# Quarters for the last part's weights, and an even split of K, in an eight-core encoder block

**Profile.** The page is one execution under the profiler, slowest core; times in us unless marked ns, Lnnn a source line. Parts: engine busy times, 40 slices in busy tenths (PEclk is TensorE's granted clock), DMA queues, the critical chain, the costliest instruction groups (busy, mean ns, idle before and its releaser), DMA issues.

```text
span 1482.9 us, 23797 instructions; the slowest of 8 cores (1466.2 to 1482.9 us)
## 1 busy us (share of the span) xinstructions
PE 1359.3 (92%) x7880; PEld 670.9 (45%) x7880; DVE 788.8 (53%) x1183; ACT 600.9 (41%) x825; POOL 299.4 (20%) x236
## 2 busy tenths in 40 slices
PE   0959999999998998799899998979999999999995
PEld 0324444444554454355455554434444444444442
DVE  1434555454554564455455567666656666574533
ACT  2225555554553342233233342234444444544454
POOL 0100211111021322000000003343332424142320
PEclk9969999999999999899999999999999999999998
DMA  9834766765587757868853528756564737363531
GB/s 212 196 92 100 194 175 175 196 175 138 107 168 148 150 108 129 124 119 137 163 124 82 110 63 220 160 146 175 177 183 137 198 122 213 128 185 119 175 103 80
DMA packets 162502, 219.01 MB, mean 148 GB/s; under 512 B 50974, under 2 KB 99623, under 8 KB 161232
## 3 DMA queue, kind: packets, MB, share of 16 engines
q1 hardware_dynamic: 121312, 141.99, 35.0%
q0 software_dynamic: 28896, 41.68, 19.2%
q10 hardware_dynamic: 12176, 33.82, 7.1%
HBM read 208.19 MB, written 50.94 MB: 175 GB/s over the span
## 4 chain that ended last, share of the span: by engine, by line
PE 70%; DMA 13%; DVE 6%; issue 3%; SPq 3%; ACT 2%; POOL 0%; ACTq 0%; DVEq 0%; POOLq 0%
PE p_pj L836 10%; PE p_pj L844 7%; DMA o_scr<-s_odb 6%; PE p_st L996 6%; PE p_od L975 5%; PE p_pj L855 4%; PE p_st L836 4%; PE p_pj L852 3%; PE p_st L1007 3%; PE p_st L951 3%; PE p_pj L996 3%; PE p_st L1018 3%; PE p_od L996 3%; PE p_st L920 2%; DMA s_masks<-pd_scr 2%
## 5 line engine op out<-in xcount | busy, mean ns | idle before, releaser
L1148 ACT ACTIVATE s_psb<-p_st 128x1024 bf16<-128x1024 f32 x192 | 183.1, 987 | 294.6 <-PE p_st L951 173.7
L836 PE MATMUL p_pj<-s_ws,s_xnb 128*128 128x512 bf16 x720 | 170.4, 383 | 0.0
L844 PE MATMUL p_pj<-s_xnb,s_ws 128*128 128x320 bf16 (+3 forms) x1008 | 166.5, 315 | 0.0
L1384 DVE COPY s_odb<-p_od 128x1024 f32<-128x1024 f32 x96 | 117.2, 1220 | 39.8 <-DMA o_scr<-s_odb 35.6
L1612 POOL TENSOR_TENSOR s_o<-s_o,s_o 128x512 f32<-128x512 f32 x60 | 93.5, 1559 | 209.5 <-DMA s_o<-o_scr 204.9
L1375 DVE TENSOR_TENSOR s_pmb<-s_psb,s_masks 128x1024 bf16<-128x1024 bf16 x128 | 89.5, 699 | 85.5 <-ACT s_psb L1148 60.2
L1602 POOL TENSOR_TENSOR s_merged<-s_mg 128x512 bf16<-128x512 f32 x64 | 87.5, 1367 | 228.5 <-DVE s_mg L1427 228.5
L1570 POOL TENSOR_SCALAR s_ws<-s_stg,s_gain 128x512 bf16<-128x512 f32 x48 | 75.8, 1589 | 264.1 <-DMA s_stg<-w_in 264.1
L844 PEld LDWEIGHTS p_pj<-s_xnb,s_ws 128*128 128x128 bf16 x1008 | 92.4, 98 | 71.5 <-issue 1.6
L975 PE MATMUL p_od<-s_pmb,s_va 128*128 128x256 bf16 (+2 forms) x960 | 103.5, 250 | 13.6 <-DVE s_odb L1384 10.3
L1281 DVE TENSOR_TENSOR s_kb<-p_pj,s_rb 128x320 bf16<-128x320 f32 (+3 forms) x126 | 65.2, 528 | 74.8 <-PE p_pj L844 74.5
(11 more groups left out here) (195 smaller groups left out, 2041.5 us busy)
## 6 DMA issues: line engine op xcount, KB each, us to landing
o_scr<-s_odb SPq DMA_DIRECT2D x192, 128.0 KB, 3.8
s_o<-o_scr SPq DMA_DIRECT2D x90, 256.0 KB, 5.4
s_rowb<-x ACTq DMA_DIRECT2D x39, 512.0 KB, 10.4
s_xt<-x_nat SPq DMA_DIRECT2D x32, 512.0 KB, 6.5
s_xnb<-x_res POOLq DMA_DIRECT2D x12, 1280.0 KB, 14.3
s_xres<-x SPq DMA_DIRECT2D x28, 512.0 KB, 5.0
out<-s_xres SPq DMA_DIRECT2D x28, 512.0 KB, 3.1
s_stg<-w_in ACTq DMA_DIRECT2D x12, 1024.0 KB, 12.6
```

The source lines that it names most:

```text
L836: ins = PE.matmul(out, lhsT=xtokens(S, t, dc), rhs=w[:, 2, dc, :] if kind == "v" else wai[:, dc, :], start=(dc == 0), stop=(dc == 7))
L844: ins = PE.matmul(out[:, 0:n], lhsT=w[:, 0, dc, 128 * p:128 * p + 128], rhs=x[:, dc, c0:c0 + n], start=(dc == 0), stop=(dc == 7))
L1148: ACT.activation(out=psb[n % 2][:, :, 0:m], in_=st_of(u, half)[:, :, 0:m], func=AF.Exp, scale=0.125).then_inc(sem("exp"), 1)
L1384: DVE.tensor_copy(out=odb[u % 2][:, :, :], in_=od[:, :, :]).then_inc(sem("od"), 1)
```

**Timings so far.**

| | us |
|---|---|
| median of 3 runs | 1491.81 |
| lowest to highest | 1484.99 to 1504.38 |
| span of the profiled execution (slowest core) | 1482.9 |
| spans of its 8 cores | 1466.2 to 1482.9 |
| PE busy | 1359.3 (92%) |
| DVE busy | 788.8 (53%) |
| ACT busy | 600.9 (41%) |
| POOL busy | 299.4 (20%) |

**Computes.**

```python
def reference(x, norm_gain, w_in, b_gate, rel_bias, w_pool, pool_scale,
              w_proj_a, w_proj_b, w_out, final_gain):
    # x (4, 8192, 1024) float32; 3 head groups of 8 heads of 64; (window, dilation) = (128,1), (512,4), (2048,16)
    h = _rmsnorm(x, norm_gain[l])
    z = h @ w_in[l]
    a_in, a_gate, q, k, v, b_gp, g_logits = jnp.split(z, splits, axis=-1)
    y_a = (_multiscale_pool(a_in, w_pool[l], pool_scale[l]) * jax.nn.silu(a_gate)) @ w_proj_a[l]
    att = _dilated_attention(q.reshape(shp), k.reshape(shp), v.reshape(shp), rel_bias)
    y_b = (att * jax.nn.silu(b_gp)) @ w_proj_b[l]
    gates = jax.nn.sigmoid(g_logits.reshape(B, S, 2, D) + b_gate[l])
    merged = gates[:, :, 0] * y_a + gates[:, :, 1] * y_b
    x = x + merged @ w_out[l]
    return _rmsnorm(x, final_gain)
```

**Change tried.** Each of the ten matrices is loaded by four DMAs of 256 rows each. The quarters of `AG` are issued in slot 2 of the steps 9 to 12, and those of the seven others ahead of `WO` in slots 1 to 3 of the steps 13 to 22, one a slot. `GA0` is given the wait that `BG` has. In steps 8, 10, 12 and 14 K is projected as 288 and 288 columns, in step 0 as 320 and 320.

```diff
--- before.py
+++ after.py
@@ -59,7 +59,7 @@
         return ((0, 320), (320, 320))
     if not begins(S):
         return ((128, 512),)
-    return ((0, 512), (512, 128)) if S == 0 else ((64, 448), (512, 128))
+    return ((0, 320), (320, 320)) if S == 0 else ((64, 288), (352, 288))
 
 
 def stage(S, half):
@@ -496,10 +496,9 @@
     conv_at = {(g, n): (("cvD" if g == 0 else "cvP"), n + 1 + (6 if g == 2 else 0)) for g in range(3) for n in range(6)}
     CONV = {(1 + n, 1): (1, n) for n in range(6)}
     CONV.update({(8 + n, 1): (2, n) for n in range(6)})
-    LOADW = {(8, 2): "AG", (12, 1): "GA1", (13, 1): "GB0", (14, 1): "BG", (15, 1): "GA0", (16, 1): "GB1",
-             (17, 1): "PAB0", (18, 1): "PAB1"}
-    lw_need = {n: 16 for n in LAST_W}
-    lw_need["PAB0"] = lw_need["PAB1"] = 32
+    LOADW = {(9 + i, 2): ("AG", i) for i in range(4)}
+    LOADW.update({(13 + n // 3, 1 + n % 3): (("GA1", "GB0", "BG", "GA0", "GB1", "PAB0", "PAB1")[n // 4], n % 4) for n in range(28)})
+    lw_need = {n: 64 for n in LAST_W}
     sq_at = {t: n + 1 for n, (_, t) in enumerate(SQUARES)}
     batch_of = {S: b for b, S in STEP_OF.items()}
     rso_at = [16 * ((b in STEP_OF) + (b == 0) + (2 if b < 10 else 1)) for b in range(len(BATCH))]
@@ -1580,19 +1579,18 @@
             pool.wait_ge("tail", 2)
             POOL.tensor_copy(out=tail[64:128, :, 64:128], in_=masks[64:128, 16:24, 64:128]).then_inc(sem("tail"), 1)
 
-        def load_last(name):
+        def load_last(name, piece):
+
+            lo, rows = 2 * piece, slice(256 * piece, 256 * piece + 256)
             if name.startswith("PAB"):
-                half = int(name[3])
-                for br in range(2):
-                    src = (wpa_d, wpb_d)[br].ap()[:, 512 * half:512 * half + 512].rearrange("(kc p) c -> p kc c", p=128)
-                    POOL.dma_start(out=lw[name][:, 4 * br:4 * br + 4, :], in_=src).then_inc(sem(("lw", name)), 16)
-                return
-            if name.startswith("WO"):
-                src = wout_d.ap()[:, 512 * int(name[2]):512 * int(name[2]) + 512]
+                w, rows, cols = (wpa_d, wpb_d)[piece // 2], slice(256 * (piece % 2), 256 * (piece % 2) + 256), 512 * int(name[3])
+            elif name.startswith("WO"):
+                w, cols = wout_d, 512 * int(name[2])
             else:
-                col = {"AG": COL_AGATE, "BG": COL_BGP, "GA0": COL_G, "GA1": COL_G + 512, "GB0": COL_G + 1024, "GB1": COL_G + 1536}[name]
-                src = win_d.ap()[:, col:col + 512]
-            POOL.dma_start(out=lw[name][:, :, :], in_=src.rearrange("(kc p) c -> p kc c", p=128)).then_inc(sem(("lw", name)), 16)
+                w = win_d
+                cols = {"AG": COL_AGATE, "BG": COL_BGP, "GA0": COL_G, "GA1": COL_G + 512, "GB0": COL_G + 1024, "GB1": COL_G + 1536}[name]
+            POOL.dma_start(out=lw[name][:, lo:lo + 2, :],
+                           in_=w.ap()[rows, cols:cols + 512].rearrange("(kc p) c -> p kc c", p=128)).then_inc(sem(("lw", name)), 16)
 
         def merge(c, oc):
             m = 8 * c + oc
@@ -1631,8 +1629,10 @@
                 if (S, p) in CONV:
                     convert(*CONV[S, p])
                 if (S, p) in LOADW:
-                    name = LOADW[S, p]
-                    if name == "AG":
+                    name, piece = LOADW[S, p]
+                    if piece:
+                        pass
+                    elif name == "AG":
                         pool.wait_ge(*K.at["u", 7, 4])
                     elif name in ("GA1", "GB0"):
                         pool.wait_ge("sq", len(SQUARES))
@@ -1640,16 +1640,15 @@
                         pool.wait_ge(("rso", 11), rso_at[11])
                     elif name in ("GB1",):
                         pool.wait_ge(*K.at[last_use[15]])
-                    elif name in ("WO0", "WO1"):
-                        pool.wait_ge(*K.at[last_use[23]])
-                    elif name == "BG":
+                    elif name in ("BG", "GA0"):
                         pool.wait_ge("cvP", 12)
-                    load_last(name)
+                    load_last(name, piece)
         for p in range(4):
             group_sums(0, p)
         pool.wait_ge("bt", 4)
-        load_last("WO0")
-        load_last("WO1")
+        for name in ("WO0", "WO1"):
+            for piece in range(4):
+                load_last(name, piece)
         for c in range(8):
             for oc in range(8):
                 if c + 1 < 8 and oc >= 4:
```

**Forecast.** The prediction took TensorE to bound the middle steps. Savings of 5 us of K-split waits, 11 us of stalls behind transfers and 3 us of clock summed to 19 us, giving 1472 us, range 1456 to 1490.

**After the run.** Run time went down by 1.1%.

| | before | after |
|---|---|---|
| median, us | 1491.86 | 1474.22 |
| lowest to highest, us | 1484.99 to 1504.38 | 1467.24 to 1479.15 |
| span of the profiled execution, us | 1482.9 | 1475.2 |
| spans of its 8 cores, us | 1466.2 to 1482.9 | 1445.9 to 1475.2 |

The ratio is 0.9888, with a 95% interval of 0.9841 to 0.9935: 1.1% faster.

The account below looks back on a forecast made before the run.

Parts of the forecast that it names:

- shorter stalls behind transfers: Middle steps, 400 to 760 us: gaps of 3.60, 4.60, 7.79 and 3.94 us behind weight loads shrink, saving 11 us.
- 3 us of clock: Middle steps: TensorE's clock, fallen to 0.83 and 0.94 behind the gaps at a cost of 8.7 us, perhaps recovers 3 us.
- The wait in the K split: Q projection's 0.43 us wait for the first K tile's bank, 12 places, should vanish with 288 and 288: 5.2 us at least.
- Adding the terms up: Whole kernel: savings of 5, 11 and 3 us sum to 19 us, most on PE's chain, nothing given back later.
- The stalls at 457 and 580 us: Expected to go, as AG comes over four steps and step 12 issues one quarter only: 3.2 and 4.2 us saved.
- The stall at 620 us: TensorE's gap of 7.79 us, after VectorE waited 11.30 us for a spill, was to halve: 4 us saved.
- The stalls after 700 us: TensorE's gaps there remain as smaller ones, some in steps that had none; no saving was counted for them.
- The case that the prediction put against itself: Steps 18 to 22, full before: bursts of three quarters cause two or three stalls of 4 to 8 us, lower clock; 1495 us.
- Three quarters in one burst: A step's three quarters probably go out together behind the load of x: 0.75 MB a step, not 1 MB, over ten steps.

**Why the prediction was right, and which step of it missed.**

The prediction said 1472 us, 19 us less than before: 5 us for the even split of K, 11 us for shorter stalls behind transfers (3.2, 4.2 and 4 us for those at 457, 580 and 620 us), and 3 us of clock. Measured were 1474.2 us, 1.1% less than before. In what follows "mean core" is the span averaged over the eight cores and the runs, and the stages are those of the median core in one profiled execution of each kernel; a long gap or stall of TensorE is one of over 0.7 us. The mean core became 15.4 us shorter, over two series of the changed kernel.

The main cause that the runs show is in the steps 8 to 12 (about 405 to 553 us), which went from 148.7 to 142.9 us: 3.6 us of short waits for the first K tile's bank and 1.8 us of stalls behind the load of `AG` are both gone. No other stage has a change as steady over the cores: the steps 13 to 23 gained 3.3 us, 6.6 in a second profile, with cores 17 us apart. The two parts of the change have to be there together, which the prediction had not seen.

That the sum came out so near is in part luck. The terms it named measure about 9 of the 19 us: 5.1 us of short waits (3.6 in the steps 8 to 12 and 1.5 behind them), 2.8 us of long stalls (1.8 and 1.0) and perhaps 1.5 us of clock. The rest of the 15.4 us lies in stages that the prediction put at nothing, up to step 8 and in the last part, or in what one profile does not resolve. Up to step 8, six profiles of kernels that are the same there and have the even split took 399.7 to 404.7 us, so that the 4.9 us that the changed kernel gained there in its profile cannot be told from chance.

- **The wait in the K split.** It was said that the Q projection waits 0.43 us for VectorE to hand back the bank of 448 columns, and that the wait vanishes with 288. It did: of 3.6 us of such waits in the steps 8 to 12 none is left, and of 1.7 us behind them 0.2; a slot with the wait took 7.53 us, one without it 7.05. Its worth, 5 us, is confirmed where nothing else is in the way: with each quarter held back until TensorE had finished the slot before its own, the uneven split cost 6.9 us of mean core, 6.1 of them in these waits.
- **Adding the terms up** is the step that missed. The sum took the two terms as independent. With the even split alone the kernel took 0.9968 of the time before, with the quarters alone 1.0016, with both 0.9888 and, in a second series, 0.9896: in mean core 4.2 and 1.1 us less, but 15.4 less together. With the split alone the stalls of the steps 8 to 12 grew from 1.8 to 4.5 us: TensorE comes earlier to a wait for the spill of the attention output that ends no earlier while `AG`, one DMA of 1 MB, is in flight for up to 25.6 us. Putting only `AG` into quarters on top of the split brought the stage from 149.5 to 142.8 us, and the mean core 3.5 us down, with a standard error of 2.4. Of the surplus of 10 us (standard error about 3) this interplay explains 3.5 to 5: on the median core the split alone cost 0.8 us in this stage, the quarters alone gained 1.4 and both gained 5.8; by the mean over the cores the three are gains of 0.9, 1.7 and 6.1. The rest is spread over the start, the steps 13 to 23 and the last part, and stays open.
- **The stalls at 457 and 580 us**, said to go, went: on the eight cores TensorE is busy for 178.7 to 180.0 us of the 180 from 460 to 640 us, where it was for 163.1 to 173.0. In the steps 8 to 12 quartering would have done without the spreading: with the even split in place, four quarters of `AG` issued at once in the old slot left 0.4 us of long gaps.
- **The stall at 620 us** was to be halved; it went, with all long gaps of the steps 13 to 16 (8.1 us on the median core before).
- **The stalls after 700 us** are the term that was mis-sized. They were to remain as smaller ones, some in steps that had none, and were put at no cost. They remained, but not smaller: 7.29 us in step 17 and 4.87 us in step 21 on the slowest core, and over the steps 17 to 22 the median core has 10.6 us of long gaps where it had 4.6. So the gain at 580 and 620 us was mostly given back: over the steps 13 to 23 the long gaps sum to 12.1 us against 13.1 before, and all that is left of the 11 us is 2.8. Of the 3 us of clock hardly any can be seen: the mean granted clock of the two dies went from 0.976 and 0.977 to 0.977 and 0.978, which by an estimate is 0.001 x 1475 = 1.5 us. The case that the prediction put against itself, bursts of three quarters that stall steps which had been full, came about; it did not turn the sign, since the stalls before 640 us were gone.
- **Three quarters in one burst.** It was said that the three quarters of a step go out together behind the load of `x`; the timeline shows them within 2.2 us. That this matters was shown by pacing them 7 us apart: the long gaps fell from 12.1 to 2.4 us, the steps 13 to 23 from 330.5 to 317.4, and the whole to 0.9804 of before, at a higher DMA share. A burst alone is not enough, however: the steps 13 to 16 have the same bursts and no long gap, and the stalls stand in the steps 17, 19 and 21, where SyncE issues loads of its own ahead of a spill.

On the way in which a load of GpSimd delays a spill of SyncE, the Trainium skill, "DMA: Bandwidth & Descriptors", section "Queues, rings and completion order", says that the queues share the same DMA engines, each of which takes turns between them by packets. The traces agree in so far as being on another queue does not protect a spill: the longest between 550 and 860 us took 14.9 to 19.8 us to land, by core, with the quarters in bursts, and 11.9 to 16.4 with them paced; how the engines took turns no trace here shows.

**What to carry to other kernels.**

A gap that a transfer makes and a short wait ahead of it can be one term, not two: what is saved before a late spill may be waited out at the spill, so price them together, and try each part with the other in place. Loads that are moved to clear one stage arrive in another: ask there, too, what they will meet, here the loads of SyncE's queue. Loads placed one a slot in the program of an engine with nothing to wait for still leave in a burst; if they are to be spread, tie each to the progress of the engine that must not be stalled. For effects under 1% on eight cores, the mean over the cores and the accounts by stage tell what the slowest core's time cannot.

**What the runs showed of the hardware.**

- One DMA of 1 MB (`AG`, cast on the way) took 14.0 to 25.6 us to land by core, with the even split of K alone; of the same bytes as four DMAs, issued within 2.9 us, the slowest took 9.9 to 18.0 us, and TensorE was stalled for 0.4 us instead of 4.5 in the steps 8 to 12 of the median core. For the seven matrices after it, quartered in the same way, no such gain showed: 9.0 us of long gaps against 10.1.
- The time to issue a DMA is not constant: the two halves of a spill took 4.50 us to issue behind other loads on SyncE's queue, where others took 1.25, and two loads that spread one row over all partitions took from 3.1 to 8.4 us, by core, over all the kernels, paced or not.
- In the paced kernel the one long stall that is left in the steps 13 to 22 stands on exactly the four cores on which those two loads took 5.6 us or more to issue; in its twin with the uneven split the one in step 17 stands on the four on which they took 6.6 us or more, against 4.2 or less on the others.
- The DMA share is a poor sign of contention: from 700 to 800 us on core 0 it was 0.77 without gaps when paced, and 0.68 with gaps in bursts.
